# One exponential over four banks for both key tiles of an attention step, in a decoder layer on eight cores

**Profile.** The page is one execution under the profiler, slowest core; times in us unless marked ns, Lnnn a source line. Parts: engine busy times, 40 slices in busy tenths (PEclk is TensorE's granted clock), DMA queues, the critical chain, the costliest instruction groups (busy, mean ns, idle before and its releaser), DMA issues.

```text
span 2564.2 us, 65967 instructions; the slowest of 8 cores (2536.9 to 2564.2 us)
## 1 busy us (share of the span) xinstructions
PE 2164.6 (84%) x22232; PEld 1075.3 (42%) x22232; DVE 1112.9 (43%) x1768; ACT 1728.4 (67%) x2080; POOL 529.6 (21%) x536
## 2 busy tenths in 40 slices
PE   3666688899788997899978899988999998998994
PEld 1333344444344443444434444444444444444442
DVE  5372534532565326643274425354453235325314
ACT  1353467577566785677756787856778877887880
POOL 3231213221221112211122112112211112122112
PEclk9788899899899998899998999988999999999996
DMA  8687978787553456544644546444553464454441
GB/s 207 142 203 175 213 157 176 192 184 172 167 165 112 109 140 185 159 122 116 184 140 120 149 123 193 131 110 141 165 170 103 127 182 119 114 155 132 112 137 66
DMA packets 411563, 382.56 MB, mean 149 GB/s; under 512 B 251952, under 2 KB 318896, under 8 KB 405040
## 3 DMA queue, kind: packets, MB, share of 16 engines
q1 hardware_dynamic: 403824, 352.08, 48.6%
q0 software_dynamic: 7424, 26.25, 7.5%
HBM read 336.45 MB, written 83.76 MB: 164 GB/s over the span
## 4 chain that ended last, share of the span: by engine, by line
PE 62%; issue 10%; DVE 10%; DMA 6%; ACT 6%; POOL 5%; SPq 1%; DVEq 0%; POOLq 0%; ACTq 0%
PE ps L1185 37%; PE ps L1258 12%; PE ps L1226 9%; ACT sb_pt L1447 5%; POOL sb_mvr L1836 2%; POOL sb_mvr L1840 2%; DMA vd<-sb_sto 1%; PE ps L1237 1%; DMA hres<-sb_row 1%; DVE sb_stt L1488 1%; DVE sb_stt L1490 1%; DMA sb_vbuf<-vd 1%; PE ps L1280 1%; DVE sb_fb L1749 1%; DMA sb_kbuf<-ktd 1%
## 5 line engine op out<-in xcount | busy, mean ns | idle before, releaser
L1447 ACT ACTIVATE sb_pt<-ps,sb_small 128x1024 bf16<-128x1024 f32 (+3 forms) x1604 | 1461.1, 962 | 547.3 <-PE ps L1226 253.9
L1185 PE MATMUL ps<-sb_xTt,sb_wr 128*128 128x512 bf16 x2592 | 655.8, 385 | 38.4 <-DVE sb_fb L1749 7.4
L1258 PE MATMUL ps<-sb_vbuf,sb_pt 128*128 128x65 bf16 x10580 | 482.1, 197 | 72.7 <-DVE sb_maps L1554 52.4
L1258 PEld LDWEIGHTS ps<-sb_vbuf,sb_pt 128*128 128x128 bf16 x10580 | 387.5, 99 | 237.8 <-issue 234.2
L1226 PE MATMUL ps<-sb_QX,sb_kbuf 32*128 32x512 bf16 (+3 forms) x1600 | 289.3, 356 | 90.4 <-ACT sb_pt L1447 64.1
L1185 PEld LDWEIGHTS ps<-sb_xTt,sb_wr 128*128 128x128 bf16 x2592 | 226.8, 99 | 270.8 <-issue 76.6
L1226 PE MATMUL ps<-sb_QT,sb_kbuf 32*128 32x512 bf16 (+3 forms) x1608 | 288.4, 353 | 40.3 <-ACT sb_pt L1447 35.4
L1757 DVE SCALAR_TENSOR_TENSOR sb_fb<-sb_fb,ps 128x512 f32<-128x512 f32 x192 | 131.8, 687 | 298.3 <-PE ps L1185 228.0
L1185 PE MATMUL ps<-sb_xT,sb_wr 128*128 128x512 bf16 x768 | 206.1, 405 | 8.0 <-DVE sb_zs L1663 3.1
L1185 PE MATMUL ps<-sb_Ot,sb_wbr 128*128 128x512 bf16 x736 | 189.2, 381 | 4.4 <-DVE sb_fb L1749 2.5
L1836 POOL TENSOR_SCALAR sb_mvr<-sb_mvr 128x1 f32<-128x1 f32 x100 | 81.7, 817 | 511.3 <-DVE sb_mvr L1493 511.1
(11 more groups left out here) (126 smaller groups left out, 2283.6 us busy)
## 6 DMA issues: line engine op xcount, KB each, us to landing
sb_wr<-wbf_cb SPq DMA_DIRECT2D x412, 256.0 KB, 3.3
sb_kbuf<-ktd SPq DMA_DIRECT2D x218, 128.0 KB, 3.5
sb_vbuf<-vd SPq DMA_DIRECT2D x218, 128.0 KB, 4.5
sb_wbr<-wbf_br SPq DMA_DIRECT2D x64, 384.0 KB, 3.7
sb_row<-x_own SPq DMA_DIRECT2D x32, 512.0 KB, 6.7
sb_row<-x_oth SPq DMA_DIRECT2D x32, 512.0 KB, 6.4
hres<-sb_row SPq DMA_DIRECT2D x32, 512.0 KB, 4.8
sb_wv<-wbf_out SPq DMA_DIRECT2D x16, 1024.0 KB, 8.3
```

What stands on the lines that cost most here:

```text
L1185: ins = e.matmul(bank(k, n), lhsT=pairs[i][0], rhs=pairs[i][1], start=(i == 0), stop=(i == len(pairs) - 1))
L1258: ins = e.matmul(ps[:, a0:a0 + VCOL], lhsT=pt[:, t.kt % 2, c * 512 + qb * 128:c * 512 + (qb + 1) * 128], rhs=vb[:, kv, :], start=(s.first ...
L1447: e.activation(out=pt[:, par, :].rearrange("p (c q) -> p c q", c=2)[:, :, t.lo:t.hi], in_=ps[:, 2 * par * 512:(2 * par + 2) * 512].rearran ...
```

**Old kernel.**

- time, median of 3 runs: 2558.63 us (2551.04 to 2564.27)
- profiled execution, its time: 2565.89 us
- its span on the slowest core: 2564.2 us
- spans of the eight cores: 2536.9 to 2564.2 us
- TensorE busy: 2164.6 us (84%), 22232 matmuls
- ScalarE busy: 1728.4 us (67%), of it the attention's exponentials 1461.1 us, 1604 of them
- VectorE busy: 1112.9 us (43%)
- GpSimd busy: 529.6 us (21%)
- mean granted TensorE clock: 0.937 to 0.943 of full speed
- chain of work that ended last: TensorE 62%, issue 10%, VectorE 10%, DMA 6%, ScalarE 6%, GpSimd 5%

**Computes.**

```python
q = dq_.reshape(b, s, DIFF_HEADS, 2, DIFF_QK_DIM)
k = dk_.reshape(b, s, DIFF_HEADS, 2, DIFF_QK_DIM)
v = dv_.reshape(b, s, DIFF_HEADS, DIFF_V_DIM)
...
sc = jnp.einsum('bqhcd,bkhcd->bhcqk', q_blk, k) * scale
dist = q_pos[:, None] - k_pos[None, :]
bias = -slopes[:, None, None] * dist[None]
sc = jnp.where((dist >= 0)[None, None, None], sc + bias[None, :, None], -jnp.inf)
p = jax.nn.softmax(sc, axis=-1)
a = p[:, :, 0] - lam * p[:, :, 1]
out = jnp.einsum('bhqk,bkhe->bqhe', a.astype(v.dtype), v)
...
att = rms_norm(att, diff_norm_g) * (1.0 - lam_init)
o_diff = att.reshape(b, s, BRANCH_WIDTH) * jax.nn.silu(diff_z)
...
y = jnp.einsum('bsnc,ncd->bsnd', o, w_branch)
g = jax.nn.sigmoid((gates + b_gate).reshape(b, s, N_BRANCH, d))
out = jnp.einsum('bsd,de->bse', jnp.sum(g * y, axis=2), w_out)
return layer_norm(DEEPNORM_ALPHA * x + out, ln_out_g, ln_out_b)
```

**Change tried.** In a step of heads 3 to 7 whose two key tiles cover the same queries (456 steps), one exponential reads all four banks. It has one bias, that of the second tile; the constant step of the bias from the first tile to the second is a factor exp(-step), which goes into the values of the first tile (an eviction that multiplies by a table, now on VectorE always) and into its column of ones, as a number that bf16 holds exactly; a second factor on the other tile, with its logarithm in the bias, makes that possible. The columns of ones are written by GpSimd into the value buffer for a load, unless the buffer holds the right ones already, and the first value product of a load waits for that write. The value buffers are 66 columns wide instead of 65. The planner's durations follow. The diff, cut to its core:

```diff
+def merged_step(s):
+    return s.h >= EXACT and len(s.tiles) == 2 and len({(t.lo, t.hi) for t in s.tiles}) == 1
...
+    def also(self, key):
+        self.at[key] = self.n
...
-            "k": 0.6, "v": 0.6, "q": 0.6, "z": 0.6, "mq": 0.6, "u": 0.7, "uh": 0.7, "g": 0.66, "out": 0.6,
+            "k": 0.6, "v": 0.69, "q": 0.6, "z": 0.6, "mq": 0.6, "u": 0.7, "uh": 0.7, "g": 0.66, "out": 0.6,
...
-        if kind in ACT_TIME:
+        if kind in ACT_TIME and kind != "v":
...
+        if merged_step(s):
+            ex = [sum(ex) - 0.2]
...
+    def scaled_by(self, i):
+
+        h = self.loads[i][1]
+        while i >= NVB and (self.loads[i - NVB][1] == h or max(self.loads[i - NVB][1], h) < EXACT):
+            i -= NVB
+            h = self.loads[i][1]
+        return i
...
+            if self.scaled_by(i) == i:
+                self.book("pool", max(free, 32.0, need - 13.0), ("scales", i), 0.7)
...
-    vbufs = [sb("vbuf%d" % i, [128, 8, VCOL], BF16) for i in range(NVB)]
+    vbufs = [sb("vbuf%d" % i, [128, 8, ACOL], BF16) for i in range(NVB)]
...
                 if s.use == 0:
                     e.wait_ge(S["vb", vk], N["vb", vk][s.load])
+                    e.wait_ge(pool, nPOOL["scales", P.scaled_by(s.load)])
                 e.wait_ge(act, nACT["exp", s.no, s.tiles[-1].kt % 2])
...
-                                       rhs=vb[:, kv, :], start=(s.first and i == 0), stop=(s.last and i == len(blocks) - 1))
+                                       rhs=vb[:, kv, 0:VCOL], start=(s.first and i == 0), stop=(s.last and i == len(blocks) - 1))
...
-            copy(store_tile(e, item)[:, :], psum(item))
+            _, s, st, tt = item
+            out = store_tile(e, item)[:, :].rearrange("p (h x) -> p h x", h=HEADS)
+            e.wait_ge(pe, nPE[item])
+            f0 = ((st == "own") * 2 + tt % 2) * HEADS
+            e.tensor_tensor(out=out, in0=psum(item).rearrange("p (h x) -> p h x", h=HEADS),
+                            in1=vscale[:, f0:f0 + HEADS].unsqueeze(2).to_broadcast([128, HEADS, DV]), op=ALU.mult).then_inc(sem, 1)
+            tally.mark(("read", item))
...
+                if merged_step(s):
+                    t = s.tiles[1]
+                    col = (((s.j - t.si) * 2 + (t.st == "own")) * 4 + t.kt) * HEADS + s.h
+                    e.wait_ge(pe, nPE["scores", s.no, 1])
+                    e.activation(out=pt[:, :, :].rearrange("p a (c q) -> p (a c) q", c=2)[:, :, t.lo:t.hi],
+                                 in_=ps[:, 0:2048].rearrange("p (g q) -> p g q", g=4)[:, :, t.lo:t.hi],
+                                 func=AF.Exp, bias=bmt[:, col:col + 1], scale=1.0).then_inc(act, 1)
+                    nACT.mark(("exp", s.no, 0))
+                    nACT.also(("exp", s.no, 1))
+                    continue
...
-        for i in range(NVB):
-            e.memset(vbufs[i][:, :, DV:VCOL], 1.0).then_inc(dve, 1)
-            nDVE.mark(("ones", i))
...
+            elif kind == "scales":
+                i = item[1]
+                h = LOADS[i][1]
+                if i == 0:
+                    e.wait_ge(S["const"], N["const"]["all"])
+                if i >= NVB:
+                    e.wait_ge(pe, nPE["values", LOADS[i - NVB][4].no])
+                e.tensor_copy(out=vbufs[i % NVB][:, :, DV:VCOL], in_=vones[:, h * 8:(h + 1) * 8].unsqueeze(2)).then_inc(pool, 1)
+                nPOOL.mark(item)
...
-                else:
-                    e.wait_ge(dve, nDVE["ones", i])
...
+def _tile_scales(step):
+
+    best = None
+    for i in range(128, 256):
+        want = i / 128.0 * math.exp(-step)
+        m, x = math.frexp(want)
+        even = math.ldexp(round(m * 256.0), x - 8)
+        off = abs(even / want - 1.0)
+        if best is None or off < best[0]:
+            best = (off, even, i / 128.0)
+    return best[1:]
...
+    fac = np.ones((2, 2, HEADS))
+    for st in range(2):
+        for h in range(EXACT, HEADS):
+            fac[st, :, h] = _tile_scales(SLOPES[h] * 128.0 * np.diff((own if st else oth)[:2])[0])
+    vones = np.zeros((128, HEADS, 8), f)
+    for kv in range(8):
+        vones[:, :, kv] = fac[kv // 4, kv % 2]
+    vscale = np.zeros((128, 4 * HEADS), f)
+    vscale[:, :] = fac.reshape(-1)
...
-                        bm[:, back, st, kt, h] = SLOPES[h] * (np.arange(128) + 128.0 * m - 512.0)
+                        bm[:, back, st, kt, h] = SLOPES[h] * (np.arange(128) + 128.0 * m - 512.0) - math.log(fac[st, kt % 2, h])
```

More of the change, by code:

```diff
@@ L2 @@
 import contextlib
+import math
 import numpy as np
@@ L942 @@
 LOOK, PART_MM, SLACK, AHEAD_MAX, LATE_MAX, BEHIND_MAX, ACT_LESS = 6, 2, 0.2, 3.0, 0.5, 3.0, 0.2
-WIDTHS = (128, 512, 24, 4, 1, 128, HALO, 64, 4)
+WIDTHS = (128, 512, 24, 4, 1, 128, HALO, 64, 4, 4 * HEADS, 8 * HEADS)
 SMALL = [(sum(WIDTHS[:i]), sum(WIDTHS[:i + 1])) for i in range(len(WIDTHS))]
@@ L1004, in build @@
     small = sb("small", [128, NSMALL], F32)
-    identf, bmt, bg, psc, gsc, lamt, hv, invc, okm = (small[:, a:b] for a, b in SMALL)
+    identf, bmt, bg, psc, gsc, lamt, hv, invc, okm, vscale, vones = (small[:, a:b] for a, b in SMALL)
     maskb = sb("maskb", [128, 128], BF16)
@@ L2129, in _core_tables @@
         invc[:, g, :] = (1.0 / np.minimum(pos + 1, w)).astype(f)[None, :]
-    return tq, okm, bm.reshape(128, 512), hv, invc.reshape(128, 64)
+    return tq, okm, bm.reshape(128, 512), hv, invc.reshape(128, 64), vscale, vones.reshape(128, 64)
 _NC_CACHE = {}
@@ L2184 @@
                 halo[16 * i:16 * i + 16] = xb[k - 1, 112:128]
-        tq, okm, bm, hv, invc = _core_tables(r)
+        tq, okm, bm, hv, invc, vscale, vones = _core_tables(r)
         m = dict(common)
@@ L2191 @@
         m["tq"] = tq
-        m["small"] = np.ascontiguousarray(np.concatenate([ident, bm, bgate, pscale, dng, lam4, hv, invc, okm], axis=1))
+        m["small"] = np.ascontiguousarray(np.concatenate([ident, bm, bgate, pscale, dng, lam4, hv, invc, okm, vscale, vones], axis=1))
         in_maps.append(m)
```

**Forecast.** The prediction took TensorE to set the time. Shorter waits (14 us) and unsized vanishing waits, against 3 us added and almost nothing for the later start, gave about -14 us: 2544 us, range 2520 to 2566 us.

**Effect.** New time over old: 0.9935, so faster.

The changed kernel took 0.9935 of the time of the kernel before, interval 0.991 to 0.996: medians of eight executions each are 2545.12 us and 2557.26 us. By the ratio the gain is 17 us of 2557. The profiled execution took 2536.96 us, the spans of its cores 2523.8 to 2535.3 us.

A forecast was written before the change was run, and what follows sets the result against it.

The forecast's parts named there:

- The exponential matters in 157 waits, so 14 us.: TensorE's waits for the exponential before new scores: some 90 fall in merged steps, each shorter by 0.15 us, 14 us gained.
- Starting later costs almost nothing.: Start of the merged exponential: four score matmuls run together in 0.39 us, ScalarE starts 0.1 us behind; cost almost nothing.
- Some waits vanish, since the order is rebuilt.: TensorE's waits for the exponential: some vanish whole because the planned order is rebuilt with shorter exponentials; no size given.
- What is added costs 3 us.: Value evictions moved to VectorE at about 0.69 us, and up to 218 GpSimd ones writes awaited by value products: 3 us.
- GpSimd's writes hold up what stands behind them and VectorE's evictions are crowded, 2575 us.: Rival: GpSimd writes delay reciprocals and layer-norm roots, crowded VectorE evictions make TensorE's fill wait, 2575 us; slower by over 0.5%: 0.14.

**Why the total came out as forecast, with three of its terms too small.**

**Main cause.** The kernel became 0.65% faster (0.991 to 0.996), 17 us, because one exponential over four banks ends sooner than two over two banks and in more than half of the merged steps TensorE's next scores wait for just that end. With the merged exponentials issued as two again behind the same wait, everything else equal, the kernel took 1.0049 of the kernel before and not 0.9935: the one instruction (1967 ns, where a pair takes 2.12 us) is worth 1.1%, about 29 us. Most of that goes into what the change costs beside it, the later start of the merged exponential and the value evictions tied to VectorE: in a plan made for two exponentials the instruction is worth as much (1.0149 of the kernel before without it, 1.0011 with it), yet it ends where the kernel before was. The plan made for the shorter exponential gives the rest, 0.9935 against 1.0011, some 19 us.

**"The exponential matters in 157 waits, so 14 us."** The forecast took TensorE's listed waits for the exponential (99.4 us, 157 times) and gave the merged steps their share, some 90. The mechanism held and the size did not: the term was 14 us and measured about 29, and less the later start (below), some 8 us, an estimated 21 are left of it. A listed wait is time in which TensorE shows as idle, and matmul records overlap. Timeline of core 1 in the kernel before (start us, duration us):

```profile
1805.83 0.39 PE L1226 MATMUL ps<-sb_QX,sb_kbuf 32*128 32x512 bf16 x2
...
1806.32 2.12 ACT L1447 ACTIVATE sb_pt<-ps,sb_small 128x1024 bf16<-128x1024 f32 x2 [0.50 <-PE ps L1226]
...
1806.66 1.89 PE L1185 MATMUL ps<-sb_wv,sb_xTo 128*128 128x512 bf16 x8
...
1808.55 0.12 PEld L1226 LDWEIGHTS ps<-sb_QX,sb_kbuf 32*128 32x128 bf16 x2 [0.50 <-issue]
1808.58 0.39 PE L1226 MATMUL ps<-sb_QX,sb_kbuf 32*128 32x512 bf16 x2
```

The fill seems to end at 1808.55, so the score matmul at 1808.58 looks as if it had followed at once. But the pair of exponentials ended at 1808.44, and the scores start 0.14 us behind it. Eight matmuls in 1.89 us, of which the last is drawn 0.38 us long, start (1.89 - 0.38) / 7 = 0.216 us apart, so up to 0.16 us of waiting hide under the last record. The distance from the end of an exponential to the next scores has a floor of 0.143 us in the trace of the kernel before; 266 of the 456 steps to be merged on core 7 (265 and 264 on cores 1 and 5) lie within 0.2 us. That count, and not 90, was the one to multiply: 266 x 0.15 = 40 us as an upper bound for the instruction, since a step that is freed meets its next limit. Between the kernel with two exponentials behind the same wait and the changed one, in the same order, 283 or 284 steps start their scores over 0.05 us earlier against the matmul before.

The Trainium skill, "Perfetto Trace Analysis", says in its opening note, of judging how near a kernel is to its roofline, that "matmul busy time (the `TensorMatrix` row) is a bad metric, because matmuls are pipelined". This case's traces agree that the matmul rows hide time. With the same 22232 matmuls in the same order TensorE's busy time was 2140.3 us in the changed kernel and 2147.5 us with two exponentials (core 7), so waiting is counted as work. In one step that both kernels have, 2.80 us from scores to scores with two exponentials and 2.65 us with one, the matmul rows show no wait at its end, while the idle time ahead of the weight load of the scores was 0.55 us with two and 0.42 us with one.

**"Starting later costs almost nothing."** This term was put at nothing because the four score matmuls run together in 0.39 us. In the timeline above the exponential starts 0.49 us after the first scores (1805.83 to 1806.32); it waits for two banks. Where it waits for all four, it starts 0.53 us after them: the medians, over the merged-type steps before which ScalarE stood idle, are 0.490 to 0.491 us in the four kernels with the wait for two and 0.531 to 0.534 us in the four with the wait for four, on each of the eight cores. So 0.04 of the 0.15 us are lost. Steps whose next scores follow the exponential within 0.2 us last 2.75 us from scores to scores in the kernel before and 2.65 us in the changed one, 0.11 us less; 266 x 0.11 = 29 us is the upper bound for the merge with its later start. Two kernels with the same order and two exponentials a step, of which one has the wait for four banks (and GpSimd's writes), price it: the 257 to 259 steps at that limit in both last 7.2 to 8.5 us longer in sum.

**"Some waits vanish, since the order is rebuilt."** Right, and given no size. With the merge in the instructions but an order planned for two exponentials the kernel took 1.0011 of the kernel before; planning for the merge gave the other 0.76%, 19 us. In the order made for the old duration TensorE comes back later than it could: from the end of the merged exponentials to the next scores it takes 242 to 256 us in sum over the 456 steps, by core, and in the changed kernel 214 to 220 us. The planner's new choice of engines for the evictions comes with the order and was not tried apart from it.

**"What is added costs 3 us."** Too small as well, and this one hid the others. Value evictions fixed to VectorE alone made the kernel before 0.40% slower (0.23 to 0.56%), 10 us, although the instruction is no longer than a copy on that engine (64 evictions of 687 ns, where a copy takes 691 ns on VectorE and 600 ns on ScalarE). The evictions lose the choice of the freer engine, and the whole order changes with it; the run does not say which of the two costs the time. The ones written by GpSimd, 178 writes of 0.24 us, added 0.14% (0 to 0.3%). Wider value buffers added nothing (1.0007, 0.9993 to 1.0021). Evictions, ones, width and the wait for four banks together, without the merge, measured 1.5% (1.0 to 2.0%) over the kernel before.

**"GpSimd's writes hold up what stands behind them and VectorE's evictions are crowded, 2575 us."** The first half of this rival did not come about: with those writes alone the kernel took 1.0014 of the kernel before (0.9999 to 1.003). The second half is the 0.40% above, real but smaller than the gain.

**The sum.** The forecast of -14 us was 14 and something for the order against 3. The runs give about -29 us for the instruction, on top of a kernel at 1.0049 that has the new order, the added parts and the later start but no merge; by the ratio the total is -17 us. It agreed because the gain and the costs were both put too small, and that is luck and not a right sum.

**What stays open.** Evictions and ones alone add up to 0.5%, where all added parts without the merge measured 1.0 to 2.0%, a ratio that rests on four executions from 2587.22 to 2621.36 us; without the longest it would be an estimated 1.2%. From the trace with the evictions alone to the one with all added parts, in the same order, the spans grow by 14 us in the mean of the eight cores (from -1 to 25 us): the wait for four banks gives some 8 us of it and the ones some 4 us by their own run. Whether anything else is left of the 1.5% was not settled. Without the merge the new plan is worth 1.0149 / 1.0049, 1.0%, but this hangs on the same four executions.

**What to carry to other kernels.**

To see whether a short instruction on another engine sets a pipelined engine's pace, measure from its end to the start of what depends on it, step by step, and count the steps at the smallest distance; the list of waits misses every stall shorter than the overlap of two matmul records. In a kernel whose order is planned from durations, change the instruction and the planner's number apart from each other; each is worth a run of its own. A merged instruction waits for the last of its inputs, so set its later start (0.04 us here) against what it saves (0.15 us). And price what a trick ties down: fixing the evictions to one engine cost 10 us here, although the instruction that does them became no longer than a copy on that engine.

**What the runs showed of the hardware.**

One exponential over four PSUM banks, 128 x 2048, takes 1967 ns where two over two banks take 2.12 us back to back; the line through the shorter forms (471 ns at 256 columns, 1112 ns at 1024) meets it within 1 ns, so reading four banks in one instruction costs nothing extra here. The time from the end of an exponential to the start of the next step's scores is never under 0.142 us, in the traces of all eight kernels. From the first of four score matmuls to the exponential that reads them it is 0.49 us when the exponential waits for the first two banks and 0.53 us when it waits for all four. A write of 128 x 8 numbers by GpSimd took 0.24 to 0.27 us.
